# A SwiGLU up-projection by seven half-size block products a chunk, with rows parked in DRAM

### Which function is being tuned?

```python
def rms_norm(x, gain):
    xf = x.astype(jnp.float32)
    y = xf * lax.rsqrt(jnp.mean(xf * xf, axis=-1, keepdims=True) + EPS)
    return (y * gain.astype(jnp.float32)).astype(x.dtype)

def swiglu(h, w_in, w_out):
    gate, up = jnp.split(h @ w_in, 2, axis=-1)
    return ((jax.nn.silu(gate) * up) @ w_out).astype(h.dtype)

        h = h + swiglu(rms_norm(h, ffn_norm[i]), ffn_w_in[i], ffn_w_out[i])
    h = rms_norm(h, final_norm)
```

### What was edited?

For chunks 1 to 21 of the first projection the product of a 1024 x 256 weight chunk (up and gate columns) and the 1024 x 512 input is computed as a 2 x 2 block product with seven half-size products instead of eight, each contracting 512 features over 256 tokens (Winograd's form of Strassen's scheme). Chunk 0 keeps the old form. The weight sums (`SA`, `SB`) are made by GpSimd for each chunk, the input sums (`TS`, split into `TSH`, `TSL`) once by VectorE during the stage before, and the results are joined by VectorE, ScalarE and GpSimd. Only the gate is scaled by the inverse root mean square ahead of silu; the output of the second projection is scaled instead of the up part. To make room, `X` (2 MB) is written to DRAM at the beginning of the stage and read back at its end, and hidden rows 5 to 10 (high and low part, 3 MB) are written after chunk 10 and read back during the last chunk, into the memory of the input sums.

```diff
+    UNIT_OF = {1: (0, 0), 6: (1, 0), 5: (1, 1), 7: (2, 0), 3: (2, 1), 4: (3, 1), 2: (3, 0)}
+    def hi_unit(a, f, b):
+        if b in (0, 3):
+            a.e.wait_ge(ws_in[slot(UP2 + f)], arrived[UP2 + f])
+        else:
+            a.e.wait_ge(*pool.at("up2_s", f, b))
+        if f == 1:
+            a.e.wait_ge(*pe.at("w", UP2 - 1 if b < 2 else UP2))
+        elif b == 0 and f > 2:
+            a.e.wait_ge(*pe.at("up2", f - 2, 1))
+        elif b:
+            a.e.wait_ge(*pe.at("up2", f - 1, (5, 3, 2)[b - 1]))
+        a.act(unit_cells(WH, f, b), unit_source(f, b), ACT.Copy, key=("up2_wh", f, b))
+    def lo_unit(v, f, b):
+        v.e.wait_ge(*acts.at("up2_wh", f, b))
+        v.tt(unit_cells(WL, f, b), unit_source(f, b), unit_cells(WH, f, b).bitcast(F32), ALU.subtract,
+             key=("up2_wl", f, b))
...
+    def sums_pool(g, f, b):
+        st = stage(UP2 + f).rearrange("p (a n) -> p a n", a=4)
+        S = sums_of(f)
...
+        if f == 2 and b == 1:
+            g.e.wait_ge(*landed("x_out"))
...
+        if b == 1:
+            g.tt(S[:, 1, :], st[:, 2, :], st[:, 3, :], ALU.add)
+            g.tt(S[:, 0, :], S[:, 1, :], st[:, 0, :], ALU.subtract, key=("up2_s", f, 1))
+        else:
+            g.tt(S[:, 2, :], st[:, 2, :], st[:, 0, :], ALU.subtract)
+            g.tt(S[:, 3, :], st[:, 1, :], S[:, 0, :], ALU.subtract, key=("up2_s", f, 2))
...
+    def part_pe(e, f, p):
+        b, x = UNIT_OF[p]
+        wh, wl = (unit(w, f, b)[:, 512 * x:512 * x + 512] for w in (WH, WL))
+        rh, rl = rows_of(p)
+        tm = [(wh[:, 128 * k:128 * k + 128], wl[:, 128 * k:128 * k + 128], rh[:, k, :], rl[:, k, :]) for k in range(4)]
+        prod(e, part_bank(f, p), tm, ("up2", f, p))
+    def up2_pe(e):
...
+        for f in range(1, 22):
+            e.wait_ge(*dve.at("up2_wl", f, 0))
+            if f > 2:
+                e.wait_ge(*dve.at("up2_c11", f - 2))
+            part_pe(e, f, 1)
+            e.wait_ge(*dve.at("up2_wl", f, 1))
...
+            part_pe(e, f, 6)
...
+            part_pe(e, f, 5)
+            e.wait_ge(*dve.at("up2_wl", f, 2))
+            part_pe(e, f, 7)
...
+            part_pe(e, f, 3)
+            e.wait_ge(*dve.at("up2_wl", f, 3))
...
+            part_pe(e, f, 4)
+            part_pe(e, f, 2)
+            pe.name("w", UP2 + f)
+    def up2_act(a):
...
+        for f in range(1, 22):
+            if f > 1:
+                hi_unit(a, f, 3)
+            if f > 1:
+                up2_silu_act(a, f - 1)
...
+            if f < 21:
+                hi_unit(a, f + 1, 0)
+            up2_copy(a, f, 1)
+            if f < 21:
+                hi_unit(a, f + 1, 1)
...
+            up2_copy(a, f, 5)
...
+            up2_hi_act(a, f - 1)
+            if f < 21:
+                hi_unit(a, f + 1, 2)
+    def up2_combined_dve(v, f):
+        e = v.e
+        e.wait_ge(*pe.at("up2", f, 4))
+        e.wait_ge(*pool.at("up2_t", f))
+        v.tt(UG[:, :, :].rearrange("p x n -> p (x n)")[:, 256:768], part_bank(f, 3, 512),
+             PC[:, 2:4, :].rearrange("p x n -> p (x n)"), ALU.add, key=("up2_cc", f))
+        e.wait_ge(*pool.at("up2_c22", f))
+        v.tt(up2_tile(f), UG[:, 1, :], RST[:, 0:L], ALU.mult, key=("up2_first", f))
+        e.wait_ge(*pe.at("up2", f, 2))
+        v.tt(UG[:, 0, 0:256], part_bank(f, 2), first_copy(f), ALU.add, key=("up2_c11", f))
...
+    def up2_dve(v):
...
+        for f in range(1, 22):
+            if f > 1:
+                up2_combined_dve(v, f - 1)
+            lo_unit(v, f, 3)
+            if f < 21:
+                lo_unit(v, f + 1, 0)
+            up2_second_dve(v, f)
+            if f > 1:
+                up2_times_dve(v, f - 1)
+            if f < 21:
+                lo_unit(v, f + 1, 1)
...
+            up2_third_dve(v, f)
...
+            up2_lo_dve(v, f - 1)
+            if f < 21:
+                lo_unit(v, f + 1, 2)
...
+    def up2_pool(g):
...
+        for f in range(1, 22):
...
+            g.tt(PC[:, 2, :], PC[:, 0, :], PC[:, 1, :], ALU.add, key=("up2_t", f))
+            e.wait_ge(*dve.at("up2_u3", f))
+            g.tt(UG[:, 1, 256:512], PC[:, 3, :], PC[:, 1, :], ALU.add, key=("up2_c22", f))
+            if f + 2 < 22:
+                sums_pool(g, f + 2, 1)
+                sums_pool(g, f + 2, 2)
...
+    def down2_pe(e):
...
+                if k == 0 and h == 0:
+                    e.wait_ge(*dve.at("up2", "lo", 4))
+                    prod(e, bank(0), tm[0:5], last=False)
+                    for i in range(3):
+                        e.wait_ge(*landed(f"h_in{i}", 2))
+                        prod(e, bank(0), tm[5 + 2 * i:7 + 2 * i], ("down2", 0) if i == 2 else None, first=False, last=False)
...
+    def down2_dve(v):
...
+            v.tt(SQT[:, k % 2, :], bank((0, 1, 2, 7)[k % 4]), RST[:, 0:L], ALU.mult)
+            if k == 0:
+                v.e.wait_ge(*landed("x_in"))
+            v.tt(xk(k), xk(k), SQT[:, k % 2, :], ALU.add, key=("down2", "x", k))
...
+        if what == "x_out":
+            e.wait_ge(*dve.at("norm4", "sum", 7))
+            e.wait_ge(*dve.at("t_fourth_full"))
+            e.dma_start(XPARK.rearrange("p (k n) -> p k n", k=8), X[:, :, :]).then_inc(landing("x_out"), 16)
...
+        elif what == "h_in":
+            for i, p in enumerate((6, 5, 7)):
+                e.wait_ge(*pe.at("up2", 21, p))
```

More of the change, by code:

```diff
@@ L298, in build, with home, kept @@
     KO = zone("KO", [128, 8, L], F32R, 16)
+    TSH, TSL = (zone(n, [128, 3, 4, 256], F32R, k) for n, k in (("TSH", 32), ("TSL", 76)))
+    TS = zone("TS", [128, 4, 4, 256], F32, 60)
+    SA = zone("SA", [128, 4, 512], F32, 52)
+    SB = zone("SB", [128, 4, 512], F32, 88)
+    UG = zone("UG", [128, 2, 512], F32, 96)
+    PC = zone("PC", [128, 4, 256], F32, 100)
+    XPARK = nc.dram_tensor("xpark", (128, 8 * L), F32, kind="Internal").ap()
+    HPARK = [nc.dram_tensor(f"hpark{i}", (128, 6 * L), F32, kind="Internal").ap() for i in range(2)]
+    def home(f):
+        return f if f < 16 else f - 11
+    def kept(f):
+        return f + 11 if 5 <= f < 11 else home(f)
     A1, AC, A2, QG, FINV, G12, RV = 0, 8, 16, 32, 40, 48, 56
@@ L330, in pairs, with blocks @@
         return False, 8, 256, [(128 * x, w[:, :, 2816 * x + 128 * f:2816 * x + 128 * f + 128]) for x in range(2)]
+    def blocks(w, f):
+        return False, 8, 256, [(x, w[:, :, 2816 * (1 - x) + 128 * f:2816 * (1 - x) + 128 * f + 128]) for x in range(2)]
     chunks = [cols(w_mod, 256 * i, 256, raw=True) for i in range(8)]
@@ L350, in build @@
     UP2 = len(chunks)
-    chunks += [pairs(u_in, f) for f in range(22)]
+    chunks += [blocks(u_in, f) for f in range(22)]
     DN2 = len(chunks)
@@ L370, in place @@
     def place(j):
[L371 removed]
+        return (j - RAW + (j > GATE) + (j > GATE + 1) + (j >= DN2)) % 2
     def stage(j):
@@ L387, in build @@
     freed[GATE + 3] = ("na_values", 7)
+    freed[DN2] = ("up2", 21, 5)
     def load_chunk(e, j):
@@ L403, in load_chunk @@
             e.wait_ge(*dve.at("wl", j - 3))
+        if UP2 <= j < DN2:
+            view = stage(j).rearrange("p (x k n) -> p x k n", x=2, k=nk)
+            for x, src in parts:
+                e.dma_start(view[:, x, :, :], src).then_inc(ws_in[slot(j)], 16)
+            return
         view = stage(j).rearrange("p (k n) -> p k n", k=nk)
@@ L1774, in up_dve, with unit, sums_of, unit_source @@
                 meta_rest_dve(v)
+    UNIT_OF = {1: (0, 0), 6: (1, 0), 5: (1, 1), 7: (2, 0), 3: (2, 1), 4: (3, 1), 2: (3, 0)}
+    def unit(w, f, b):
+        p1 = place(UP2 + 1)
+        if b == 0:
+            return w[:, p1, 0:512] if f % 2 else w[:, p1, 1536:2048]
+        return (w[:, p1, 512:1536], w[:, 1 - p1, 0:1024], w[:, 1 - p1, 1024:2048])[b - 1]
+    def sums_of(f):
+        return SA if f == 1 else SB
+    def unit_source(f, b):
+        st = stage(UP2 + f)
+        if b == 0:
+            return st[:, 0:512]
+        if b == 3:
+            return st.rearrange("p (x n) -> p x n", x=2)[:, :, 512:1024]
+        return sums_of(f)[:, 2 * b - 2:2 * b, :].rearrange("p x n -> p (x n)")
@@ new lines, in unit_cells @@
+    def unit_cells(w, f, b):
+        u = unit(w, f, b)
+        return u.rearrange("p (x n) -> p x n", x=2) if b == 3 else u
+    def hi_unit(a, f, b):
[10 more added lines that the diff above has]
+        a.act(unit_cells(WH, f, b), unit_source(f, b), ACT.Copy, key=("up2_wh", f, b))
@@ new lines, in lo_unit @@
+    def lo_unit(v, f, b):
+        v.e.wait_ge(*acts.at("up2_wh", f, b))
+        v.tt(unit_cells(WL, f, b), unit_source(f, b), unit_cells(WH, f, b).bitcast(F32), ALU.subtract,
+             key=("up2_wl", f, b))
+        if b == 3:
+            dve.name("wl", UP2 + f)
+    def sums_pool(g, f, b):
+        st = stage(UP2 + f).rearrange("p (a n) -> p a n", a=4)
+        S = sums_of(f)
+        if b == 1:
+            g.e.wait_ge(ws_in[slot(UP2 + f)], arrived[UP2 + f])
+        if f == 2 and b == 1:
+            g.e.wait_ge(*landed("x_out"))
+        if f > 1:
+            g.e.wait_ge(*dve.at("up2_wl", f - 1, b))
+        if b == 1:
```

(247 more changed lines are left out.)

### What does the profiler show before the change?

One profiled execution on the slowest core, in us unless ns is written; L12 is line 12 of the kernel. 1 busy time (PEld: TensorE's weight loads), 2 busy tenths in 40 slices (PEclk: granted clock), 3 DMA queues, 4 the chain that ended last, 5 costly groups with the idle time before them and its releaser, 6 DMA issues.

```text
span 1680.7 us, 20208 instructions
## 1 busy us (share of the span) xinstructions
PE 1640.0 (98%) x7941; PEld 1333.0 (79%) x7941; DVE 919.1 (55%) x1262; ACT 632.4 (38%) x816; POOL 92.6 (6%) x130
## 2 busy tenths in 40 slices
PE   8999999999999999999999999999999999999997
PEld 3588777878887888888888789977768888888885
DVE  5665686677667654444444574145766544444323
ACT  2352458432233343333332533146653332223221
POOL 0100000111010000000000100003420000000000
PEclk9899999999999999999999999999999999999998
DMA  9432101755444233332234221224442333332331
GB/s 320 129 119 80 44 26 51 226 164 179 160 150 151 64 102 85 101 101 77 86 103 131 86 76 52 76 65 96 97 127 75 101 100 101 100 90 66 92 104 51
DMA packets 227365, 176.71 MB, mean 105 GB/s; under 512 B 15812, under 2 KB 213316, under 8 KB 227270
## 3 DMA queue, kind: packets, MB, share of 16 engines
q1 hardware_dynamic: 220662, 151.23, 30.9%
q0 software_dynamic: 6608, 24.19, 4.4%
HBM read 166.84 MB, written 2.13 MB: 101 GB/s over the span
## 4 chain that ended last, share of the span: by engine, by line
PE 83%; DVE 9%; ACT 4%; issue 1%; SPq 1%; DMA 1%; DVEq 0%; POOLq 0%; POOL 0%; ACTq 0%
PE PS L477 23%; PE PS L479 23%; PE PS L478 23%; PE PS L2393 2%; PE PS L486 1%; DVE WL L92 1%; DVE T L92 1%; DMA MODW<-in_w_mod 1%; PE PS L498 1%; PE PS L500 1%; PE PS L499 1%; SPq L2682 1%; PE PS L649 1%; ACT WH L88 1%; DVE SUMS L111 1%
## 5 line engine op out<-in xcount | busy, mean ns | idle before, releaser
L477 PE MATMUL PS<-XH,WH 128*128 128x512 f32 (+2 forms) x1264 | 481.1, 381 | 3.2 <-DVE WL L92 1.1
L478 PE MATMUL PS<-XL,WH 128*128 128x512 f32 (+2 forms) x1264 | 476.8, 377 | 0.0
L479 PE MATMUL PS<-XH,WL 128*128 128x512 f32 (+2 forms) x1264 | 476.8, 377 | 0.0
L92 DVE TENSOR_TENSOR WL<-WS,WH 128x2048 fp32r<-128x2048 f32 (+3 forms) x131 | 272.8, 2083 | 209.4 <-ACT WH L88 206.6
L477 PEld LDWEIGHTS PS<-XH,WH 128*128 128x128 f32 (+1 forms) x1264 | 236.0, 187 | 48.9 <-DVE WL L92 2.0
L479 PEld LDWEIGHTS PS<-XH,WL 128*128 128x128 f32 (+1 forms) x1264 | 235.9, 187 | 44.8
L478 PEld LDWEIGHTS PS<-XL,WH 128*128 128x128 f32 (+1 forms) x1264 | 236.0, 187 | 43.2 <-issue 0.7
L88 ACT ACTIVATE WH<-WS 128x2048 fp32r<-128x2048 f32 (+3 forms) x131 | 229.1, 1749 | 76.2 <-PE PS L479 46.7
L477 PE MATMUL PS<-HH,WH 128*128 128x512 f32 x352 | 137.2, 390 | 0.2 <-DVE WL L92 0.2
L478 PE MATMUL PS<-HL,WH 128*128 128x512 f32 x352 | 136.9, 389 | 0.0
L479 PE MATMUL PS<-HH,WL 128*128 128x512 f32 x352 | 136.9, 389 | 0.0
(11 more groups left out here) (373 smaller groups left out, 2294.7 us busy)
## 6 DMA issues: line engine op xcount, KB each, us to landing
WS<-in_w_in SPq DMA_DIRECT2D x24, 1024.0 KB, 5.4
WS<-in_ffn_w_up SPq DMA_DIRECT2D x44, 512.0 KB, 4.9
WS<-in_ffn_w_in SPq DMA_DIRECT2D x44, 512.0 KB, 4.8
MSRC<-in_w_mod POOLq DMA_DIRECT2D x32, 512.0 KB, 4.9
WS<-in_fox_w_in SPq DMA_DIRECT2D x16, 1024.0 KB, 5.6
WS<-in_ffn_w_down SPq DMA_DIRECT2D x16, 704.0 KB, 4.5
WS<-in_ffn_w_out SPq DMA_DIRECT2D x16, 704.0 KB, 4.5
MODW<-in_w_mod SPq DMA_DIRECT2D x8, 1024.0 KB, 11.7
```

What stands on the lines that cost most here:

```text
L92: self.e.tensor_tensor(o, a, b, op).then_inc(*self.done.to(*key))
L477: e.matmul(o, lh, rh, start=first and i == 0, stop=False)
L478: e.matmul(o, lh, rl, start=False, stop=False)
L479: ins = e.matmul(o, ll, rh, start=False, stop=last and i == n - 1)
```

### How long did it take before?

| What | Value |
|---|---|
| median of 3 runs | 1679.61 us (1678.21 to 1684.54) |
| span of the profiled execution | 1680.7 us |
| TensorE busy, whole span | 1640.0 us (98%) |
| VectorE, ScalarE, GpSimd busy, whole span | 919.1, 632.4, 92.6 us |
| 1285 to 1465 us, inside the stage that changes: TensorE | 180.00 of 180.00 us |
| the same: VectorE, ScalarE, GpSimd | 90.56, 60.09, 0.00 us |
| the same: granted TensorE clock, DMA share, GB/s | 1.00, 0.34, 96 |
| matmuls of 512 columns in the chain that ended last (lines 477 to 479) | 69% of the span |

### Did it help?

The kernel now needs 2.9% more time.

| | Before | After |
|---|---|---|
| median | 1678.91 us (4 runs) | 1729.89 us (4 runs, 1724.52 to 1737.56) |
| ratio after to before | | 1.029, 95% interval 1.025 to 1.034 |
| profiled execution: span (time of that run) | 1680.7 us | 1722.9 us (1724.73 us) |

What follows compares the result with a forecast made beforehand. TensorE was taken to bound the changed stage. Its products' -17 us, borders +3 and single costs +4, +2 and +0.7 summed to -7, so about 1672 us, with a range of 1662 to 1691 us.

Steps and rivals of the forecast that it cites:

- both fit: Changed stage, per chunk of 10.1 us: VectorE's 8.5 us and GpSimd's about 6.7 us each fit.
- the weight pieces would be ready 5 us ahead: Changed stage: weight pieces are ready some 5 us before TensorE wants them.
- The strongest way to the other side: Changed stage: VectorE, waiting for ScalarE and GpSimd, needs 11.3 us a chunk and sets the pace; 15 us more, 1695 us.
- TensorE's term: Chunks of the changed stage: 84 products at 0.12 us take 10.08 instead of 10.88 us, saving 17 us over 21 chunks.
- The borders between groups: TensorE, changed stage: seven borders a chunk instead of two, with more waits, cost 0.15 us a chunk, 3 us.
- Single costs: Stage start 4 us, hidden rows read back near its end 2 us, rescaling each output at the very end 0.7 us.
- the sums of chunk 2 behind the parked residual rows: Stage start: two chunks after VectorE's input work, GpSimd's sums wait until the residual rows are out: 4 us.

### Why was the prediction wrong?

The forecast was 1672 us, 7 us faster than before, in a range of 1662 to 1691; the measured time was 1729.89 us.

**What decided it.** VectorE and GpSimd take turns at SBUF, the on-chip memory. When a VectorE operation with both inputs in SBUF meets a GpSimd operation that reads SBUF, the later one stands still until the earlier is nearly done. In the changed stage such operations of the two engines need, undisturbed, 6.45 and 6.60 us a chunk, and they hardly overlap. VectorE's list, 8.4 us undisturbed, is busy 11.55 us a chunk; with its gaps that makes 12.80 us instead of 10.88, and TensorE waits for weight pieces. With GpSimd's sums cut to 8 columns, all else in place, the kernel took 1692.2 us: 38 of the 51 us came back. In the kernel before, four added GpSimd additions a chunk met VectorE's split of 2048 columns; shifted by 0.8 us they made it 2.99 instead of 2.29 us. The Trainium skill, SBUF — State Buffer, "Who interferes with whom", states this rule: a VectorE instruction with two SBUF inputs contends with a GpSimd instruction that reads SBUF, and one with at most one SBUF input, outside the 2-port modes, does not. The trace agrees, with 2.15 instead of 1.28 us for GpSimd's sum beside a split and an unchanged 0.69 us for VectorE's operation with a PSUM input. The same page of the Trainium skill, under "SBUF: two separate sides", says that whichever starts first gets the port pair for the whole instruction. The trace agrees nearly: the second seems to get going some 0.14 us before the recorded end of the first.

**The step that failed** is "both fit": VectorE's 8.5 us and GpSimd's 6.7 us were each set against the chunk alone, by durations from stretches where the other engine was idle or, for GpSimd's 1.28 us, where VectorE read PSUM. The work that both do in SBUF had to be added instead: 13.05 us, more than the 10.08 us of TensorE and the 10.88 us of the old chunk. VectorE's busy time came to 11.55 us a chunk instead of 8.5. That the weight pieces would be ready 5 us ahead rested on the same step; instead TensorE waited 12.6 us in 80 for them.

The trace of the kernel before already had the sign, in the attention ahead of the changed stage, where both engines work from SBUF. GpSimd's addition took 1.27 us with nothing in its way and 3.14 us when VectorE's split had begun before it, and the split, which began while the first addition ran, 2.41 us instead of 2.29 (timelines of the kernel before, GpSimd and then VectorE):

```profile
1176.52 1.27 POOL L92 TENSOR_TENSOR QO<-QT,QHZ 64x512 fp32r<-64x512 f32 x1 [6.96 <-ACT QHZ L88]
1177.94 3.14 POOL L92 TENSOR_TENSOR QO<-QT,QHZ 64x512 fp32r<-64x512 f32 x1
...
1177.54 2.41 DVE L92 TENSOR_TENSOR WL<-WS,WH 128x2048 fp32r<-128x2048 f32 x1
```

**The strongest way to the other side**, a VectorE that sets the pace at 11.3 us a chunk, was the right place with the wrong mechanism and size: it was put down to waits for ScalarE and GpSimd between VectorE's operations, and those came to gaps of 0.1 us. With GpSimd's sums cut, VectorE's list took 10.54 us a chunk, not 11.3, and with them whole 12.80.

**TensorE's term** was right: 84 products of 256 columns at 0.12 us. With GpSimd's sums and one of VectorE's splits cut, a chunk took 10.08 us.

**The borders between groups**, put at 0.15 us a chunk, cost nothing: 10.08 us holds seven of them. The 0.21 us read at one border of the kernel before stands where products of another shape follow (16 partitions instead of 128), which the seven groups here don't have; that this makes the difference is inferred.

**Single costs** were put at 4 us at the start, 2 us for the parked rows and 0.7 us at the end. Measured between the two traces: 6.8 us up to the first product of chunk 1 (1.8 of VectorE falling behind, 5.0 of TensorE waiting for the first low weights), 3.6 us in the second projection, of which 2.5 us is a wait for parked rows, and 0.5 us at the end. In size they match roughly, 11 against 7 us, but the cause at the start was mis-stated. Not the sums of chunk 2 behind the parked residual rows made the wait, but VectorE: its splits of the input and of the first weights stood ahead of chunk 1 and were themselves held up by GpSimd's first sums. GpSimd did wait 4.8 us for the parked residual rows, but in the kernel with GpSimd's sums and one VectorE split cut from chunk 3 on, where this wait is the same, TensorE waited only 0.7 us more for weights in all 21 chunks. Timeline of the kernel after, VectorE, then TensorE:

```profile
1310.20 3.77 DVE L92 TENSOR_TENSOR TSL<-TS,TSH 128x768 fp32r<-128x768 f32 x2
1314.08 1.56 DVE L92 TENSOR_TENSOR WL<-WS,WH 128x512 fp32r<-128x512 f32 x1
...
1315.70 0.58 PE L501 MATMUL PS<-XH,WH 128*128 128x256 f32 x1 [4.84 <-DVE WL L92]
```

The two input splits took 3.77 us together where two earlier ones took 0.96 each, and the first weight split 1.56 instead of 0.69: some 2.7 of the 5 us are turn-taking as well, and the two input sums ahead of them add another 1.1 (2.14 us together instead of 1.00).

**What would be left.** With GpSimd's sums cut, VectorE was busy 9.3 us a chunk, so most of the turn-taking was gone, and the kernel still took 1692.2 us, 12 more than before: the chunks then gain only 3.6 us (225.9 instead of 229.5), against 11 us of single costs. That places 7 of the 12 us; 2.6 more lie in code ahead of the change in that trace, and the rest was not placed. Only with a VectorE split cut as well did a single run come level with the kernel before (1675.1 and 1676.4 us, where runs of one kernel lie up to 11 us apart). In its trace the seven products gain 14 us over 21 chunks, and the start of the stage gives 7 of it back. This kernel leaves out work, so 14 us is what TensorE allows and not what the full kernel would reach. How the other cost of the start would change with another order of VectorE's work wasn't tried.

### What carries over to other kernels?

Before work is moved to GpSimd, add up what both engines do with both inputs in SBUF in one period: for a `tensor_tensor` of VectorE with both inputs in SBUF and GpSimd's additions it is the sum that must fit, not each alone. The sum came within 2% of the chunk in two of the runs here and lay below it in two others, so it is about the least to allow for. A duration read where the neighbour is idle is a lower bound; look in the same trace for a stretch where both are busy, and for one operation of one shape with two durations. And a count of multiplications is no count of time: here 12.5% fewer columns in products half as long gave 7.4% (10.88 to 10.08 us), and the start of the stage alone used up half of that.

### What did the runs show of the hardware that was not expected?

- The turn-taking goes by whole operations and by who came first: a VectorE split of 16 columns took 0.56 us beside GpSimd's sums, 0.18 us without. Starts less than 0.05 us apart don't tell who wins: at 1308.48 us VectorE's input sum was the one held (1.62 instead of 0.48 us), though GpSimd's began at 1308.52. ScalarE is not touched: its splits of 1024 columns took 1.06 us with GpSimd's sums whole and with them cut.
- Two inputs in SBUF are not the only case. In the kernel before, VectorE's CAST of 4 columns took 0.17 us at 1202.24 us, with GpSimd idle, and 1.28 us at 1186.46 us, where a GpSimd addition of 1.26 us had begun 0.02 us earlier.
- A product's fixed part: 512 columns come every 0.227 us and 256 every 0.120 us, so about 0.013 us a product, an estimate from the two, does not depend on the columns (2 x 0.120 - 0.227).
- During the wait of 4.8 us ahead of chunk 1 the granted clock fell from 2.4 to 1.2 GHz, and it came back about 7 us later, some 4.4 us after TensorE had resumed. Windows view of the kernel after:

```profile
1312.00:1314.00 2.00, 0.00 (x0) 0.00 (x0) 1.87 (x2) 1.86 (x3) 1.92 (x2) 0.82 0.69 262
1314.00:1316.00 2.00, 0.30 (x1) 0.31 (x2) 1.81 (x2) 0.87 (x1) 1.09 (x1) 0.50 0.93 393
1316.00:1318.00 2.00, 2.00 (x11) 2.00 (x11) 1.84 (x3) 1.77 (x3) 0.00 (x0) 0.50 1.24 352
...
1320.00:1322.00 2.00, 2.00 (x18) 2.00 (x18) 1.90 (x2) 0.38 (x1) 1.92 (x2) 0.97 1.18 317
```

  Products of 256 columns started 0.213 instead of 0.12 us apart there, so some 20 products cost about 2 us more. The shorter waits inside the chunks, up to 1.1 us from 1320 to 1480 us, left it at 1.00 there.
